# A hybrid decoder step with 32 experts: entry to the expert loop reordered, and the weight ring run in half units

## The diff under test

At the entry, the first block's transposition (`turn(1)`) is put ahead of the wait for the expert order; GpSimd's float32 subtractions `h_rest` also wait for `diag_ready`, the end of VectorE's work on the order; the table gets a layout in which one copy takes all four rows, so that two copies stand before `table_ready` where there were six operations; TensorE reads the total block count after the loop, not before it; and SyncE enters the loop's fetches without first waiting for the split of h (`h_split` at 3), with the half unit that waited for it fetched after the first of them. `table_rows` moves to other columns of the arena.

In the loop, each fetch of 2 MB is two fetches of 1 MB (columns 0 to 2047 and 2048 to 4095 of each partition), each with a wait and a completion semaphore of its own, and TensorE signals after the first half of a unit's matmuls that this half is free, and waits there for the second half.

```diff
-ORDER_AT = MAX_BLOCKS + 2 + NEXP
+ORDER_AT, FIRST_AT = 2 * MAX_BLOCKS, 3 * MAX_BLOCKS
+TOTAL_AT = FIRST_AT + NEXP
...
     # SyncE
         load_rows(gate2[2][0:64], 10, gate2_in)
-        sp.wait_ge(h_split, 3)
-        load_half(1)
         sp.wait_ge(table_ready, 1)
...
-        with sp.Fori(0, NEXP // 4 - 1) as g:
+        def load_group(g):
             for u in range(4 * EXPERT_UNITS):
...
+                sp.wait_ge(early_used, EXPERT_UNITS * blocks + u % EXPERT_UNITS)
+                sp.dma_start(ring[:, u % SLOTS, 0:2048], ins["w_moe"][bass.ds(expert, 1), j, :, 0:2048].rearrange("a p n -> p (a n)")).then_inc(unit_in[u % SLOTS], 16)
                 sp.wait_ge(unit_used, EXPERT_UNITS * blocks + u % EXPERT_UNITS)
-                sp.dma_start(ring[:, u % SLOTS, :], ins["w_moe"][bass.ds(expert, 1), j, :, :].rearrange("a p n -> p (a n)")).then_inc(unit_in[u % SLOTS], 16)
+                sp.dma_start(ring[:, u % SLOTS, 2048:4096], ins["w_moe"][bass.ds(expert, 1), j, :, 2048:4096].rearrange("a p n -> p (a n)")).then_inc(late_in[u % SLOTS], 16)
+                if isinstance(g, int) and u == 0:
+                    sp.wait_ge(h_split, 3)
+                    load_half(1)
+        load_group(0)
+        with sp.Fori(1, NEXP // 4 - 1) as g:
+            load_group(g)
...
     # GpSimd, h_rest_of
             pool.wait_ge(gathered, 1)
+            pool.wait_ge(diag_ready, 1)
...
     # VectorE
-        done(X.tensor_scalar(slot_base, table[:, 1, :], float(BLOCK), None, ALU.mult))
-        done(X.tensor_copy(table_i[0:1, 0:MAX_BLOCKS], table[0:1, 0, :]))
-        done(X.tensor_copy(table_i[0:1, ORDER_AT:ORDER_AT + NEXP], table[0:1, 2, 0:NEXP]))
-        X.tensor_copy(table_i[0:1, MAX_BLOCKS + 1:MAX_BLOCKS + 1 + NEXP], table[0:1, 3, 0:NEXP]).then_inc(used("table"), 1)
+        done(X.tensor_copy(table_i[0:1, :], aux_bank("table")[0:1, 0:4 * MAX_BLOCKS]))
+        done(X.tensor_copy(table_i[0:1, TOTAL_AT:TOTAL_AT + 1], cum_of[0:1, NEXP - 1:NEXP]), table_ready)
+        X.tensor_scalar(slot_base, table[:, 1, :], float(BLOCK), None, ALU.mult).then_inc(used("table"), 1)
         aux_taken(dve, "table")
-        done(X.tensor_copy(table_i[0:1, MAX_BLOCKS:MAX_BLOCKS + 1], cum_of[0:1, NEXP - 1:NEXP]))
-        done(X.tensor_copy(table_i[0:1, MAX_BLOCKS + 1 + NEXP:ORDER_AT], cum_of[0:1, NEXP - 1:NEXP]), table_ready)
...
     # TensorE
+        turn(1)
         pe.wait_ge(diag_ready, 1)
         aux_free("table")
         mm(aux_bank("table")[:, 0:4 * MAX_BLOCKS], ones[0:NEXP, :], table_rows[0:NEXP].rearrange("p a g -> p (a g)"),
            start=True, stop=True).then_inc(aux_ready, 1)
-        turn(1)
...
         pe.sem_inc(unit_used, EXPERT_UNITS - 1)
+        pe.sem_inc(early_used, EXPERT_UNITS - 1)
+        for j in range(SLOTS):
+            pe.sem_inc(late_in[j], 16)
         pe.wait_ge(table_ready, 1)
-        n_blocks = pe.value_load(table_i[0:1, MAX_BLOCKS:MAX_BLOCKS + 1], min_val=NEXP, max_val=MAX_BLOCKS - 1)
...
+            def late_half(j):
+                u = EXPERT_UNITS * c + j
+                pe.wait_ge(late_in[u % SLOTS], 48 * g + 16 * (u // SLOTS + 1))
...
                     for k in range(4):
+                        if k == 2:
+                            last.then_inc(early_used, 1)
+                            late_half(j)
                         for a in range(2):
```

More of the change, by code:

```diff
@@ L177, in build @@
     arena = sb("arena", [P, ARENA])
-    table_i = sb("table_i", [1, ORDER_AT + NEXP], I32)
+    table_i = sb("table_i", [1, 4 * MAX_BLOCKS], I32)
     top_i = sb("top_i", [P, 3, 8], U32)
@@ L287, in build @@
     top_sum = cut(4560, 3)
-    table_rows = cut(1536, 4, MAX_BLOCKS)
+    table_rows = cut(5056, 4, MAX_BLOCKS)
     after_router = xT[:, :, :].rearrange("p k t -> p (k t)")
@@ L312, in build @@
     unit_in = [sem(f"unit_in{s}") for s in range(SLOTS)]
+    late_in = [sem(f"late_in{s}") for s in range(SLOTS)]
+    early_used = sem("early_used")
     state_in = [sem(f"state_in{i}") for i in range(4)]
@@ L493, in _ @@
         load_rows(gate2[2][0:64], 10, gate2_in)
-        sp.wait_ge(h_split, 3)
-        load_half(1)
         sp.wait_ge(table_ready, 1)
         def blocks_before(e):
-            return sp.value_load(table_i[0:1, bass.ds(MAX_BLOCKS + 1 + e, 1)], min_val=1, max_val=MAX_BLOCKS)
+            return sp.value_load(table_i[0:1, bass.ds(FIRST_AT + e, 1)], min_val=1, max_val=MAX_BLOCKS)
         def expert_at(place):
             return sp.value_load(table_i[0:1, bass.ds(ORDER_AT + place, 1)], min_val=0, max_val=NEXP - 1)
-        with sp.Fori(0, NEXP // 4 - 1) as g:
+        def load_group(g):
             for u in range(4 * EXPERT_UNITS):
@@ L957, in _ @@
         act.wait_ge(table_ready, 1)
-        n_blocks = act.value_load(table_i[0:1, MAX_BLOCKS:MAX_BLOCKS + 1], min_val=NEXP, max_val=MAX_BLOCKS - 1)
+        n_blocks = act.value_load(table_i[0:1, TOTAL_AT:TOTAL_AT + 1], min_val=NEXP, max_val=MAX_BLOCKS - 1)
         act.wait_ge(y_clean, 1)
@@ L1492, in _ @@
         dve.wait_ge(table_ready, 1)
-        n_blocks = dve.value_load(table_i[0:1, MAX_BLOCKS:MAX_BLOCKS + 1], min_val=NEXP, max_val=MAX_BLOCKS - 1)
+        n_blocks = dve.value_load(table_i[0:1, TOTAL_AT:TOTAL_AT + 1], min_val=NEXP, max_val=MAX_BLOCKS - 1)
         dve.wait_ge(sample_spread, 2)
@@ L2088, in _ @@
             for c in range(4):
-                before = pe.value_load(table_i[0:1, bass.ds(4 * g + (MAX_BLOCKS + 1 + c), 1)], min_val=0, max_val=MAX_BLOCKS - 1)
-                through = pe.value_load(table_i[0:1, bass.ds(4 * g + (MAX_BLOCKS + 2 + c), 1)], min_val=1, max_val=MAX_BLOCKS - 1)
+                before = pe.value_load(table_i[0:1, bass.ds(4 * g + (FIRST_AT + c), 1)], min_val=0, max_val=MAX_BLOCKS - 1)
+                through = pe.value_load(table_i[0:1, bass.ds(4 * g + (FIRST_AT + 1 + c), 1)], min_val=1, max_val=MAX_BLOCKS - 1)
                 with pe.Fori(before + 1, through + 1) as i:
                     expert_block(i, g, c)
+        n_blocks = pe.value_load(table_i[0:1, TOTAL_AT:TOTAL_AT + 1], min_val=NEXP, max_val=MAX_BLOCKS - 1)
         pe.wait_ge(pick_widened, 1)
```

## The program it belongs to

```python
def moe(x, router_w, router_b, w1, b1, w2, b2):          # x: (320, 1024)
    logits = (x @ router_w).astype(jnp.float32) + router_b.astype(jnp.float32)
    top_v, top_i = lax.top_k(logits, TOP_K)               # 4 of 32
    gates = jax.nn.softmax(top_v, axis=-1)
    ...
    def expert_block(args):
        xblk, e = args
        hdn = xblk @ w1[e] + b1[e]                        # w1[e]: 1024 x 2048
        g, up = hdn[:, :D_FF], hdn[:, D_FF:]
        g = jnp.minimum(g, SWIGLU_LIMIT)
        up = jnp.clip(up, -SWIGLU_LIMIT, SWIGLU_LIMIT)
        act = (up + 1.0) * (g * jax.nn.sigmoid(g * SWIGLU_ALPHA))
        return act @ w2[e] + b2[e]                        # w2[e]: 1024 x 1024
    ...
    y = jnp.zeros((T + 1, D), yb.dtype).at[tok_buf].add(yb * gate_buf[:, None].astype(yb.dtype))
    return y[:T]

def block(...):
    ...
    x = x + g1 * ((ga * oa + gb * ob + gc * oc) @ w_out)
    h2 = rmsnorm(x, ln_ffn_g) * (1.0 + sc2) + sh2
    f = moe(h2.reshape(B * L, D), router_w, router_b, moe_w1, moe_b1, moe_w2, moe_b2).reshape(B, L, D)
    x = x + g2 * f
```

## Where the time went without the edit

| what | value |
|---|---|
| median of 3 runs | 1496.12 us (1495.77 to 1498.29) |
| the profiled execution's own time | 1500.92 us |
| its span | 1498.8 us |
| TensorE matmul busy | 1440.3 us (96%) |
| VectorE busy | 639.7 us (43%) |
| ScalarE busy | 374.4 us (25%) |
| GpSimd busy | 135.5 us (9%) |
| HBM traffic | 495 MB, 330 GB/s over the span |
| L2052, matmuls of units 0 to 3 | x2176, 483.8 us busy |
| L2079, matmuls of units 4 and 5 | x1088, 248.5 us busy |
| fetches of expert units, 2048 KB each | x191, 20.7 us from issue to landing (median) |

### One profiled run, no edit

The page is one execution under the profiler, slowest core; times in us unless marked ns, Lnnn a source line. Parts: engine busy times, 40 slices in busy tenths (PEclk is TensorE's granted clock), DMA queues, the critical chain, the costliest instruction groups (busy, mean ns, idle before and its releaser), DMA issues.

```text
span 1498.8 us, 21628 instructions
## 1 busy us (share of the span) xinstructions
PE 1440.3 (96%) x8358; PEld 611.8 (41%) x8359; DVE 639.7 (43%) x1052; ACT 374.4 (25%) x618; POOL 135.5 (9%) x127
## 2 busy tenths in 40 slices
PE   5999999999999969999999999999999999999998
PEld 3455565555554543333333333333333333333332
DVE  1241223664268484443443433434435334344354
ACT  2133332312242243121221221221212212212121
POOL 0000000315149420000000000000000000000000
PEclk9999999999999969999999999999999999999999
DMA  9873533353243959999999989999999999999995
GB/s 376 303 290 115 197 122 132 104 182 127 73 153 118 340 231 379 429 427 428 429 429 428 428 374 429 427 428 429 430 427 428 429 385 428 429 427 429 429 429 233
DMA packets 40957, 495.78 MB, mean 331 GB/s; under 512 B 5492, under 2 KB 6292, under 8 KB 11988
## 3 DMA queue, kind: packets, MB, share of 16 engines
q1 hardware_dynamic: 36052, 480.21, 77.5%
q0 software_dynamic: 4864, 14.98, 3.6%
HBM read 490.44 MB, written 4.73 MB: 330 GB/s over the span
## 4 chain that ended last, share of the span: by engine, by line
PE 87%; DMA 6%; DVE 4%; ACT 1%; issue 1%; SPq 0%; POOL 0%; DVEq 0%; POOLq 0%; ACTq 0%
PE ps L2052 29%; PE ps L1598 17%; PE ps L2079 15%; PE ps L1601 5%; DMA memory<-in_w_moe 5%; PE ps L1978 4%; PE ps L1560 4%; PE ps L1994 3%; PE ps L1576 2%; DMA memory<-in_w_dense 1%; PE ps L1999 1%; PE ps L2059 1%; DMA arena<-in_cache_v 1%; PE ps L1710 1%; PE ps L1737 1%
## 5 line engine op out<-in xcount | busy, mean ns | idle before, releaser
L2052 PE MATMUL ps<-memory,arena 128*64 128x512 f32 x2176 | 483.8, 597 | 9.7 <-DMA memory<-in_w_moe 5.8
L1598 PE MATMUL ps<-memory,xT 128*128 128x512 f32 x672 | 297.3, 597 | 1.8 <-ACT xT L785 1.5
L2052 PEld LDWEIGHTS ps<-memory,arena 128*64 128x64 f32 x2176 | 153.4, 137 | 309.3 <-issue 292.5
L2079 PE MATMUL ps<-memory,arena 128*64 128x512 f32 x1088 | 248.5, 598 | 0.1
L1598 PEld LDWEIGHTS ps<-memory,xT 128*128 128x128 f32 x672 | 124.7, 190 | 150.3 <-issue 146.9
L2079 PEld LDWEIGHTS ps<-memory,arena 128*64 128x64 f32 x1088 | 72.4, 136 | 138.2 <-issue 127.5
L1515 DVE TENSOR_SCALAR arena<-ps 128x512 f32<-128x512 f32 x34 | 23.5, 691 | 243.4 <-PE ps L2059 243.4
L934 ACT ACTIVATE xT<-ps 128x512 f32<-128x512 f32 x35 | 20.9, 599 | 317.1 <-PE ps L1978 313.4
L1523 DVE SCALAR_TENSOR_TENSOR xT<-ps,arena,mod 128x1024 f32<-128x1024 f32 x68 | 87.0, 1279 | 8.7 <-PE ps L1994 8.7
L1526 DVE TENSOR_TENSOR R<-R,xT 128x1024 f32<-128x1024 f32 x68 | 83.3, 1225 | 2.4
L1601 PE MATMUL ps<-memory,xT 128*64 128x256 f32 x672 | 80.9, 396 | 0.0
(11 more groups left out here) (338 smaller groups left out, 1245.5 us busy)
## 6 DMA issues: line engine op xcount, KB each, us to landing
memory<-in_w_moe SPq DMA_DIRECT2D x191, 2048.0 KB, 20.7
memory<-in_w_dense SPq DMA_DIRECT2D x33, 2048.0 KB, 9.3
memory<-in_state POOLq DMA_DIRECT2D x8, 256.0 KB, 6.8
out_sample_retention<-memory POOLq DMA_DIRECT2D x8, 256.0 KB, 5.2
memory<-mod_rows SPq DMA_DIRECT2D x4, 512.0 KB, 8.7
memory<-in_w_moe SPq DMA_DIRECT2D x2, 1024.0 KB, 11.3
arena<-in_b POOLq DMA_DIRECT2D x9, 128.0 KB, 3.6
R<-in_x_prompt SPq DMA_DIRECT2D x1, 1024.0 KB, 10.2
```

Of the source, the lines that this page charges most:

```text
L1598: last = mm(banks[t][0], xT[:, k, t * P:t * P + P], wv[:, k, :], start=(k == 0), stop=(k == KD - 1), skip_group_check=True)
L2052: last = mm(ps[64 * a:64 * a + 64, half, :], xgT[:, k, j % 2, :], wv[:, k, HALF * a:HALF * a + HALF], start=(j % 2 == 0 and k == 0), stop= ...
L2079: last = mm(ps[64 * a:64 * a + 64, 2, :], actT[:, k, j - 4, :], wv[:, k, HALF * a:HALF * a + HALF], start=False, stop=(j == 5 and k == 3), ...
```

## Forecast, written ahead of the run

The prediction took the loop as bound by TensorE and full DMA engines, and the entry by TensorE's wait for the expert order. Savings of 4.5 us (entry) and 5 us (loop) summed to 9.5 us, giving 1486.5 us, range 1481 to 1493.

## Timing with the edit

The edit cost 0.51% of the run time.

The changed kernel takes 1504.07 us, the median of 8 runs, beside 1497.0 us for the kernel before: a ratio of 1.0051 with a 95% interval from 1.0035 to 1.0067, so it is slower by 5 to 10 us. The forecast was 1486.5 us.

What follows compares the result with a forecast made beforehand.

Steps and rivals of the forecast that it cites:

- What bounds the loop: Expert loop: TensorE without a gap and DMA engines full at 428 GB/s, with TensorE waiting on fetches 5.8 us in all.
- The halves' gain in the loop: Expert loop: fetches freed and awaited in halves remove most of the 5.8 us of TensorE's waits, 5 us.
- The price of the shorter rows: Rival, loop: 1 MB fetches in half-length rows move 2% slower, waits grow about 16 us, time near 1503 us; slower 0.09.
- The added waits and signals in the loop: Expert loop: added waits cost nothing when already met, as TensorE was busy 259.98 of 260.00 us with one per unit.
- The held operations at the entry: Entry: with GpSimd held back, three VectorE operations cost about 0.2 us each, some 5.5 us less.
- GpSimd's work with 2 us on the table's copies: Entry: GpSimd now runs beside the table's copies, charged as a loss of 2 us.
- 4.5 us were forecast: Entry: net saving of all the entry's terms, 4.5 us, all on the path.
- The fewer copies: Entry: fewer copies for the table save perhaps 0.5 us.
- The load that was moved out: Entry, between the table's last copy and first expert matmul: one value load less saves perhaps 0.5 us.

## Looking back

### Why the prediction was wrong

**The outcome.** The kernel became slower by 0.5% (0.35 to 0.67%), some 7 us, where 10 us less was forecast. It lost at two places. The fetches of the expert loop ran at 421 to 422 GB/s in place of 428 to 429, because half a unit is fetched in rows of 8 KB in place of 16 KB; net of what the halves give back, the loop took 4.48 us more (2.99 us with the old entry; the new entry by itself, with whole fetches, added 0.96 us to the loop). At the entry the first expert matmul came 18.05 us after the expert order's last reduction, in place of 13.82 us, because one VectorE operation was held for 10.53 us beside GpSimd; of the 4.23 us lost there 3.48 us were left at the start of the second block. With the new entry and whole fetches the kernel took 0.30% more than before, with the old entry and halved fetches 0.32% more: each place costs about half.

**What bounds the loop: right.** TensorE and the DMA engines were both full (259.98 us busy of 260, fetches at 428 GB/s), and a lower rate of the fetches showed in the time.

**The halves' gain in the loop, put at 5 us: right in size.** Fetching 2 MB in one transfer but in rows of 8 KB, with no finer wait or release, made the loop 8.92 us longer; with the finer waits and releases it was 2.99 us longer. The difference, 5.93 us, is what they give back. It was measured at 422 GB/s, where the waits to be saved were larger (12.5 us with whole fetches in rows of 8 KB, 5.8 us in the kernel before); no run had the finer waits at the full rate for which the 5 us were forecast.

**The price of the shorter rows: the step that failed in the loop.** The sum took the fetches' rate as unchanged, and the slower rate stood only as a rival, at 2% and 16 us. Measured it is 1.6% (421 to 422 for 428 to 429 GB/s) and 8.92 us, less than 1.6% of the some 800 us that the rival took as limited by the fetches (12.8 us). It is the shorter rows and not the number of transfers: the transfers of 2 MB in rows of 8 KB had as many completion packets as the kernel before (5492 packets under 512 B) and the same 422 GB/s. At these rates 2 MB take 4.89 us and 4.97 us, and each of 16 engines has 8 rows more in them; so a further row costs an engine about 10 ns, an estimate from the two rates. The Trainium skill, DMA: Bandwidth & Descriptors, under "Rules for kernel authors", asks for 128 partitions and at least 1 MiB a transfer for the most bandwidth; both kernels meet this, and their rates differ all the same (428 to 429 and 421 to 422 GB/s).

**The added waits and signals in the loop, put at nothing: right.** A block without a late fetch takes 27.04 us before and after.

**The held operations at the entry, 5.5 us to be saved by holding GpSimd back until the order is finished: right, and paid for elsewhere.** The three operations of the order that had taken 6.2 us beside GpSimd took 0.16 to 0.28 us each. The forecast charged GpSimd's work with 2 us on the table's copies. That is the step that failed at the entry: the copies were hardly touched (0.41 and 0.14 us), but ahead of them in VectorE's queue stood an operation that fills the matrix by which TensorE gathers a block's rows (the pick), and it took 10.53 us in place of 0.36. By the code nothing reads what this pick writes: the first block has a matrix of its own, and the second block's is made in the loop. With the pick moved behind the copies the table was ready 8.4 us before the pick's end, and TensorE still started 3.82 us after the subtraction that frees a PSUM bank for which it waits, and which the queue holds behind the pick as well. With the pick behind that release too, the first expert matmul came 8.42 us after the reduction, 5.40 us sooner than before where 4.5 us were forecast, and the kernel, with its fetches still at 422 GB/s, took 0.9990 of the time before (0.9975 to 1.0006): that shows the held pick, in that place of the queue, as the cause at the entry. The fewer copies, put at 0.5 us, did their part: the table's signal came 0.58 us after the first read of its bank began, in place of 1.25 us.

**Why the hold is longer than before.** Taking away GpSimd's new wait did not bring the old entry back: four operations of the order were then held for 12.5 us, and the kernel took 0.59% more than before. The first block's transposition, moved ahead of the table, lets ScalarE go on with the split at once, so that GpSimd's six subtractions follow each other without the hole of 6.50 us in which the table had gone through. This is read from the traces; no run moved the transposition alone. Forecasting each operation's own saving missed that. The Trainium skill, SBUF — State Buffer, under "Who interferes with whom", says that a VectorE instruction with two SBUF inputs contends with a GpSimd instruction that reads SBUF; the pick, with two SBUF inputs, agrees (10.53 us), and so does the copy from PSUM, which has no SBUF input and went through in 0.41 us beside GpSimd.

**A term left out.** TensorE's nine new semaphore increments ahead of the loop delay the first matmul by 1.35 us, seen with the old entry (3.12 to 4.47 us after the subtraction) and with the new one (2.47 to 3.82 us). The load that was moved out, put at 0.5 us, gave back 0.65 us (3.12 to 2.47 us).

**What stays open.** Why the gain of 9.6 us at the entry with the pick moved (18.05 to 8.42 us) is worth less in the end is read from one trace only: its loop took 2.17 us more than the changed kernel's, and its first loop fetch came later after the first expert matmul (6.73 us in place of 3.88). That delay cannot be all of it: with the old entry and halved fetches it was 6.21 us, and that loop was the shortest of those with halved fetches (848.75 us). No run tried to start the fetches sooner. Splitting a unit so that its rows stay 16 KB long was not tried either, nor rows of 8 KB that are fetched in the order in which they lie in HBM. No run left the entry's pick out, though its result is not read. The 0.96 us that the new entry alone adds to the loop have no tested cause.

### What to carry to other kernels

Before a fetch is cut in two, look whether the cut shortens its rows, and whether the stretch already runs at the full rate of the DMA engines; there a lower rate lengthens every stretch that the fetches limit, and finer waits have to earn that back first. When work of GpSimd is moved, go through VectorE's queue at the place where it lands, operation by operation, up to the release that others wait for: an operation that nobody needs yet, or that nobody needs at all, holds everything queued behind it. And a wait that looks like a loss may be what keeps two engines apart; see what starts sooner when it goes.

### What the runs showed of the hardware

- With 128 partitions and transfers of 2 MB, rows of 16 KB moved at 428 to 429 GB/s and rows of 8 KB at 422 GB/s; halving the transfers to 1 MB at the same row length changed nothing (421 to 422 GB/s).
- A VectorE operation that is held beside GpSimd is not always let in after one GpSimd instruction: the pick was held past five of them (10.53 us, of 2.1 us each), while in another run two operations were held for one (2.24 and 2.01 us) and the next for three (6.19 us).
- An increment of a semaphore by TensorE ahead of the loop cost about 0.15 us (nine in 1.35 us). One load of a value from the table into its registers, taken out of a row of three, brought the first matmul 0.65 us nearer; the loads themselves stand in the trace of the kernel before at 0.31 to 0.49 us each.
